# Six gates of each first mixer as an exponential, a reciprocal and a product, with rotations moved and quarter-blocks cut

## The diff under test

Six gates of each first mixer (`gz` 0 and 1, `mz` 0 to 3) leave as `exp(-x)` into `mixed`. A new stage `gate` on VectorE adds one, takes the reciprocal and multiplies by the projection, which stays in its PSUM bank until then; the bank is kept out of the rotation of banks between the two. The gates `lz` stay with `Silu`. The rotations move: 4 to level 16, 0 and 1 around level 32, 2 to level 64, 3 and 4 of the list behind the first output of the delta rule, and ScalarE's copy of the first transposed probabilities waits for the last rotation. At level 64 of the solver, D and U are made and subtracted for one 64x64 quarter only. In the recurrence of the second block, each product is made for the two 64x64 blocks on the diagonal (level 64: for the one quarter), and VectorE's masked copy is made for each block (level 64: a plain copy of the quarter).

```diff
-        out += [..., proj("gz", 0), ("vT", l)]
+        out += [..., proj("gz", 0), ("vT", l), ("gate", l, "gz", 0)]
-                  8: (...), 16: ([("ukv", l, 1, 0)], [("ukv", l, 1, 1)]),
-                  32: (rots[0:3], rots[3:5]), 64: ([proj("mz", 0)], [("sc", f"m{l}", 0)])}
+                  8: (...), 16: ([("ukv", l, 1, 0)], [("ukv", l, 1, 1), rots[0]]),
+                  32: ([rots[1]], [proj("mz", 0)]), 64: ([rots[2]], [("sc", f"m{l}", 0)])}
-        out += [..., ("tri", l, 1, 1), ("trid", l, 1, 1)]
+        out += [..., ("tri", l, 1, 1), ("trid", l, 1, 1), ("gate", l, "gz", 1)]
-        out += [("gdn_u", l, 0), ("att", m, 0), ("sm", m, 0), proj("mz", 1), ("gdn_o", l, 0), ("gdn_u", l, 1), ("pt", m, 0)]
+        out += [("gate", l, "mz", 0), ("gdn_u", l, 0), ("att", m, 0), ("sm", m, 0), proj("mz", 1), ("gdn_o", l, 0), rots[3], rots[4], ("gdn_u", l, 1), ("pt", m, 0)]
-        out += [..., ("gdn_o", l, 1), ("sm", m, 1)]
+        out += [..., ("gdn_o", l, 1), ("sm", m, 1), ("gate", l, "mz", 1)]
-        out += [proj("mz", 2), ("gdn_n", l, 1), ("parts", f"h{l}", "c", "a")]
+        out += [proj("mz", 2), ("gdn_n", l, 1), ("gate", l, "mz", 2), ("parts", f"h{l}", "c", "a")]
-        out += [("pt", m, 2), ("att", m, 3), ("pv", m, 2), ...]
+        out += [("pt", m, 2), ("att", m, 3), ("gate", l, "mz", 3), ("pv", m, 2), ...]
...
-            return [(slice(0, P), slice(0, P))] if s == LEVELS[-1] else [(slice(d, d + 64), slice(d, d + 64)) for d in (0, 64)]
+            if s == LEVELS[-1]:
+                lower, upper = slice(64, P), slice(0, 64)
+                return [(upper, lower)] if flip else [(lower, upper)]
+            return [(slice(d, d + 64), slice(d, d + 64)) for d in (0, 64)]
...
+                    if st[2] in ("gz", "mz"):
+                        kept.add(new.bank[st])
...
-                    copy(mixed[:, i:i + 2, :], st, src, ("gate", l, name, j), func=ACT.Silu)
+                    if name == "lz":
+                        copy(mixed[:, i:i + 2, :], st, src, ("gate", l, name, j), func=ACT.Silu)
+                    else:
+                        copy(mixed[:, i:i + 2, :], st, src, ("gate_e", l, name, j), func=ACT.Exp, scale=-1.0)
...
+                    if (name[0], hp) == ("m", 0):
+                        ac.wait_ge(*at(("qp", int(name[1]), 3)))
...
+            def st_gate(st):
+                _, l, name, j = st
+                i = GATES[name] + 2 * j
+                g = ("proj", l, name, j)
+                m = mixed[:, i:i + 2, :]
+                dv.wait_ge(*at(("gate_e", l, name, j)))
+                TS(m, m, 1.0, None, ALU.add).then_inc(*dv.mark())
+                dv.wait_ge(*dv.last())
+                eng.reciprocal(m, m).then_inc(*dv.mark())
+                dv.wait_ge(*dv.last())
+                TTs(m, ps(g, 2, S), m, ALU.mult).then_inc(*dv.mark(("gate", l, name, j), frees=g))
...
# the recurrence, TensorE and VectorE
-                        ins = mm(b[:, i * P:i * P + P], hk[:, h, n * P:n * P + P], hX[:, h, n * P:n * P + P])
+                        if s == LEVELS[-1]:
+                            ins = mm(b[0:64, i * P + 64:i * P + P], hk[:, h, n * P:n * P + 64], hX[:, h, n * P + 64:n * P + P])
+                            continue
+                        for d in (0, 64):
+                            c = n * P + d
+                            ins = mm(b[d:d + 64, i * P + d:i * P + d + 64], hk[:, h, c:c + 64], hX[:, h, c:c + 64])
...
-                    mask = over(C(f"level{s}").bitcast(U32), 4)
-                    eng.copy_predicated(ST[:, 4 * g:4 * g + 4, :], mask, ps(gk, 4, P)).then_inc(*dv.mark(("ST",), frees=gk))
+                    if s == LEVELS[-1]:
+                        eng.tensor_copy(ST[0:64, 4 * g:4 * g + 4, 64:P], ps(gk, 4, P)[0:64, :, 64:P]).then_inc(*dv.mark(("ST",), frees=gk))
+                        dv.wait_ge(*dv.last())
+                        continue
+                    for d in (0, 64):
+                        rows_, cols = slice(d, d + 64), slice(d, d + 64)
+                        mask = over(C(f"level{s}")[rows_, cols].bitcast(U32), 4)
+                        eng.copy_predicated(ST[rows_, 4 * g:4 * g + 4, cols], mask, ps(gk, 4, P)[rows_, :, cols]).then_inc(
+                            *dv.mark(("ST",), frees=gk))
                     dv.wait_ge(*dv.last())
```

More of the change, by code:

```diff
@@ L145 @@
 PAIRS = DFF // 256
-LABEL = dict(pt="pv", gdn_u="gdn_o", gdn_w="gdn_o", gdn_n="gdn_o", sc="att")
+LABEL = dict(gate="proj", pt="pv", gdn_u="gdn_o", gdn_w="gdn_o", gdn_n="gdn_o", sc="att")
 def ffn_of(st):
@@ L165, in schedule @@
         out += [proj("gk", 1), ("l2", l, 0), proj("gv", 0), ("silu", l, 1), ("decay", l), proj("lz", 0), proj("gv", 1)]
-        out += [("decay_b", l), ("l2", l, 1), proj("lz", 1), ("silu", l, 2), ("mla_norm", l), proj("gz", 0), ("vT", l)]
+        out += [("decay_b", l), ("l2", l, 1), proj("lz", 1), ("silu", l, 2), ("mla_norm", l), proj("gz", 0), ("vT", l), ("gate", l, "gz", 0)]
         out += [("gdn_a", l, n) for n in range(2)]
@@ L169, in schedule @@
         beside = {2: ([("uq", l, 0)], [("uq", l, 1)]), 4: ([("uq", l, 2)], [("uq", l, 3)]),
-                  8: ([("ukv", l, 0, 0)], [("ukv", l, 0, 1)]), 16: ([("ukv", l, 1, 0)], [("ukv", l, 1, 1)]),
-                  32: (rots[0:3], rots[3:5]), 64: ([proj("mz", 0)], [("sc", f"m{l}", 0)])}
-        out += [("tri", l, 0, 1), ("trid", l, 0, 1), proj("gz", 1), ("tri", l, 1, 1), ("trid", l, 1, 1)]
+                  8: ([("ukv", l, 0, 0)], [("ukv", l, 0, 1)]), 16: ([("ukv", l, 1, 0)], [("ukv", l, 1, 1), rots[0]]),
+                  32: ([rots[1]], [proj("mz", 0)]), 64: ([rots[2]], [("sc", f"m{l}", 0)])}
+        out += [("tri", l, 0, 1), ("trid", l, 0, 1), proj("gz", 1), ("tri", l, 1, 1), ("trid", l, 1, 1), ("gate", l, "gz", 1)]
         m = f"m{l}"
@@ L176, in schedule @@
                 out += [("tri", l, n, s)] + beside[s][n] + [("trid", l, n, s)]
-        out += [("gdn_u", l, 0), ("att", m, 0), ("sm", m, 0), proj("mz", 1), ("gdn_o", l, 0), ("gdn_u", l, 1), ("pt", m, 0)]
-        out += [("sc", m, 1), ("gdn_w", l), ("gdn_n", l, 0), ("att", m, 1), ("pv", m, 0), ("gdn_o", l, 1), ("sm", m, 1)]
-        out += [proj("mz", 2), ("gdn_n", l, 1), ("parts", f"h{l}", "c", "a")]
+        out += [("gate", l, "mz", 0), ("gdn_u", l, 0), ("att", m, 0), ("sm", m, 0), proj("mz", 1), ("gdn_o", l, 0), rots[3], rots[4], ("gdn_u", l, 1), ("pt", m, 0)]
+        out += [("sc", m, 1), ("gdn_w", l), ("gdn_n", l, 0), ("att", m, 1), ("pv", m, 0), ("gdn_o", l, 1), ("sm", m, 1), ("gate", l, "mz", 1)]
+        out += [proj("mz", 2), ("gdn_n", l, 1), ("gate", l, "mz", 2), ("parts", f"h{l}", "c", "a")]
         out += [("pt", m, 1), ("att", m, 2), ("pv", m, 1), ("sm", m, 2), ("parts", f"h{l}", ("b", 0)), proj("mz", 3)]
-        out += [("pt", m, 2), ("att", m, 3), ("pv", m, 2), ("sm", m, 3), ("parts", f"h{l}", ("b", 1))]
+        out += [("pt", m, 2), ("att", m, 3), ("gate", l, "mz", 3), ("pv", m, 2), ("sm", m, 3), ("parts", f"h{l}", ("b", 1))]
         o = ("outp", f"h{l}", 16)
@@ L616, in ps, with quarters @@
             return v
-        def quarters(s):
-            return [(slice(0, P), slice(0, P))] if s == LEVELS[-1] else [(slice(d, d + 64), slice(d, d + 64)) for d in (0, 64)]
+        def quarters(s, flip=False):
+            if s == LEVELS[-1]:
+                lower, upper = slice(64, P), slice(0, 64)
+                return [(upper, lower)] if flip else [(lower, upper)]
+            return [(slice(d, d + 64), slice(d, d + 64)) for d in (0, 64)]
         def bcast(ap, n):
@@ L898, in st_proj @@
                     feature_major(st, st, wv, [(c, P) for c in range(0, n, P)], KD, [xh, xl])
+                    if st[2] in ("gz", "mz"):
+                        kept.add(new.bank[st])
+            def st_gate(st):
+                kept.discard(new.bank[("proj", *st[1:])])
             def st_lru(st):
@@ L1005, in st_trid @@
                     for h in range(4):
-                        for at_rows, at_cols in quarters(s):
+                        for at_rows, at_cols in quarters(s, True):
                             o = b[at_rows, h * P:h * P + P][:, at_cols]
@@ L1210, in st_pv @@
                 if (name[0], hp) == ("m", 0):
-                    kept.clear()
+                    kept.discard(new.bank[("o", int(name[1]), 0)])
             def down(st, i, ts, ks, used=False):
@@ L1454, in _ @@
             PEX = dict(lru_b=None, lru_c=None, silu=None, decay_b=st_decay_b, vT=st_vT, norm=st_norm, ab=st_ab, abt=st_abt, parts=None, hg_n=st_hg_n, proj=st_proj, lru=st_lru, decay=st_decay, l2=st_l2, mla_norm=st_mla_norm,
-                       gdn_a=st_gdn_a, tri=st_tri, trid=st_trid, gdn_u=st_gdn_u, gdn_w=st_gdn_w, gdn_n=st_gdn_n, sc=st_sc, gdn_o=st_gdn_o, uq=st_uq, rot=st_rot, ukv=st_ukv, att=st_att, sm=None, pt=st_pt, pv=st_pv,
```

(6 more changed lines are left out.)

## What the kernel has to compute

```python
o_a = rmsnorm(o_a, gdn_out_norm).reshape(B, S, GDN_WIDTH) * jax.nn.silu(gz)        # 512 wide
o_b = causal_block_attention(qf, kf, vm) * jax.nn.silu(mz)                         # 1024 wide
o_c = rg_lru(u, ...) * jax.nn.silu(lz)                                             # 512 wide
mixed = jnp.concatenate([o_a, o_b, o_c], axis=-1)
return x + mixed @ w_out
...
# within gated_delta_rule: a unit lower triangular system for each chunk of 64
sol = lax.linalg.triangular_solve(a_mat, rhs, left_side=True, lower=True, unit_diagonal=True)
...
# within hgrn2_recurrence, for each chunk of 64
scores = jnp.einsum('bhtd,bhsd,bhtsd->bhts', q_, k_, decay)
```

## The kernel as it stood

| | |
|---|---|
| median of 3 runs | 1659.18 us (1657.63 to 1662.73) |
| the profiled execution | 1661.63 us, span 1659.9 us, mean granted TensorE clock 0.985 |
| TensorE (PE) busy | 1590.7 us, 96% |
| VectorE (DVE) busy | 1031.9 us, 62% |
| ScalarE (ACT) busy | 894.0 us, 54% |
| the chain that ended last | PE 78%, DVE 11%, ACT 8%, issue 1%, DMA 1% |

### Its profile

How to read it: one execution, slowest core, us unless ns; L and a number is a source line. 1 busy time by engine, 2 the same in 40 slices (tenths; PEclk the granted TensorE clock), 3 DMA queues, 4 the chain that set the end, 5 groups by cost and what they waited for, 6 DMA issues and landing times.

```text
span 1659.9 us, 24422 instructions
## 1 busy us (share of the span) xinstructions
PE 1590.7 (96%) x10098; PEld 1379.4 (83%) x10098; DVE 1031.9 (62%) x1585; ACT 894.0 (54%) x1420; POOL 64.3 (4%) x58
## 2 busy tenths in 40 slices
PE   7999989998998999999999999989999999999999
PEld 7989877998887778889988888879888888678887
DVE  6877674897756655555685654555655555765544
ACT  4986473596555546445536544444554446754442
POOL 0013000011200000000000000000000001000000
PEclk9999999999999999999999999999999999999999
DMA  6634224452412565555422665644565553245652
GB/s 223 190 94 142 77 77 152 141 178 62 150 61 93 191 227 181 190 187 161 151 95 79 206 195 182 191 120 146 180 225 179 178 177 128 77 153 183 197 178 101
DMA packets 205695, 253.06 MB, mean 152 GB/s; under 512 B 19216, under 2 KB 185360, under 8 KB 205456
## 3 DMA queue, kind: packets, MB, share of 16 engines
q1 hardware_dynamic: 205584, 251.50, 47.6%
HBM read 250.43 MB, written 1.05 MB: 152 GB/s over the span
## 4 chain that ended last, share of the span: by engine, by line
PE 78%; DVE 11%; ACT 8%; issue 1%; DMA 1%; SPq 0%; POOL 0%; DVEq 0%; ACTq 0%; POOLq 0%
PE bank L799 76%; ACT arena L1482 4%; DVE weights_rest L2029 3%; DVE arena L2177 2%; ACT weights_high L1482 2%; PE bank L1257 1%; ACT L1477 1%; ACT L1482 1%; DMA ring<-in_w_in 1%; PE bank L856 1%; DVE xT_rest L2422 1%; PE bank L1191 0%; DVE x L2391 0%; PE bank L836 0%; DVE arena L2282 0%
## 5 line engine op out<-in xcount | busy, mean ns | idle before, releaser
L2029 DVE TENSOR_TENSOR weights_rest<-ring,weights_high 128x1024 fp32r<-128x1024 f32 (+3 forms) x414 | 476.4, 1195 | 172.6 <-ACT weights_high L1482 171.0
L1482 ACT ACTIVATE weights_high<-ring 128x1024 fp32r<-128x1024 f32 (+3 forms) x414 | 400.1, 1020 | 133.1 <-PE bank L799 115.2
L799 PE MATMUL bank<-weights_high,xT_high 128*128 128x512 f32 (+2 forms) x880 | 334.3, 384 | 8.8 <-DVE xT_rest L2422 3.5
L799 PE MATMUL bank<-weights_high,xT_rest 128*128 128x512 f32 (+2 forms) x816 | 305.9, 375 | 0.0
L1482 ACT ACTIVATE arena<-bank 128x512 f32<-128x512 f32 (+5 forms) x313 | 142.3, 476 | 284.1 <-PE bank L799 275.7
L799 PE MATMUL bank<-xT_high,weights_high 128*128 128x256 f32 (+1 forms) x944 | 278.8, 295 | 5.2 <-DVE xT_rest L2123 2.5
L799 PE MATMUL bank<-xT_rest,weights_high 128*128 128x256 f32 (+1 forms) x944 | 271.9, 288 | 0.0
L799 PE MATMUL bank<-xT_high,weights_rest 128*128 128x256 f32 (+1 forms) x912 | 262.4, 288 | 0.0
L799 PE MATMUL bank<-weights_rest,xT_high 128*128 128x512 f32 (+2 forms) x696 | 260.5, 378 | 0.0
L799 PEld LDWEIGHTS bank<-weights_high,xT_high 128*128 128x128 f32 x880 | 165.9, 189 | 41.7 <-issue 5.4
L799 PEld LDWEIGHTS bank<-xT_high,weights_high 128*128 128x128 f32 (+1 forms) x944 | 184.5, 195 | 13.1 <-DVE weights_rest L2029 5.3
(11 more groups left out here) (186 smaller groups left out, 1956.6 us busy)
## 6 DMA issues: line engine op xcount, KB each, us to landing
ring<-in_w_in SPq DMA_DIRECT2D x36, 1024.0 KB, 5.3
ring<-in_ffn_w_gate SPq DMA_DIRECT2D x71, 512.0 KB, 4.0
ring<-in_ffn_w_up SPq DMA_DIRECT2D x71, 512.0 KB, 5.0
ring<-in_ffn_w_down SPq DMA_DIRECT2D x34, 1024.0 KB, 4.9
ring<-in_w_out SPq DMA_DIRECT2D x22, 1024.0 KB, 4.9
ring<-in_w_in_a SPq DMA_DIRECT2D x11, 1024.0 KB, 5.3
ring_more<-in_ffn_w_down SPq DMA_DIRECT2D x10, 1024.0 KB, 4.9
ring_more<-in_ffn_w_gate SPq DMA_DIRECT2D x17, 512.0 KB, 4.0
```

The source lines that it names most:

```text
L799: return eng.matmul(o, a, b, start=first, stop=last)
L1482: return eng.activation(dst, src, func, **kw_)
L2029: TTs(rest_slot(b)[:, part], raw_slot(b)[:, part], high_slot(key)[:, part].bitcast(F32), ALU.subtract).then_inc(*dv.mark(("rest", key, z)))
```

## Timing with the edit

Run time went up by 2.9%.

The changed kernel takes 1707.74 us (median of four, 1706.88 to 1708.49), against 1658.88 us before: a ratio of 1.029, 95% interval 1.0272 to 1.0308. It is 49 us slower.

The account below looks back on a forecast made before the run. TensorE, busy for 96% of the span, was taken as the bound. Gains of 6 us a layer, 12 us for two, plus 6 us in the second mixer's recurrence made -18 us: 1641 us, range 1626 to 1657.

Parts of the forecast that it names:

- The gates on VectorE: First mixers: 18 VectorE operations of 128x512 a layer, reciprocals among them, charged 3 us a layer for stages made late.
- held banks add little: First mixers: PSUM banks kept for the gates were expected to cost little; no figure was given.
- The rival: Reciprocal of 4 us or more holds up solver and softmax; TensorE empties: 10 us a layer lost, about 1668 us; slower 0.11.
- Table loads: First mixers' softmax: the exponential shares its table, so loads of 1.28 us leave the chain of waits; 2 us a layer.
- Rotations and the quarter of the last level: First mixers' solver: spread rotations return a 2.78 us wait and slow stretch, about 5 us a layer; smaller records save 2.
- The recurrence of the second mixer: Second mixer: smaller records save TensorE 11 us; half counted, 6 us, as VectorE with two copies may become the bound.

## Afterwards

### Why the prediction was wrong

The forecast was 1641 us, a gain of 18 us, and the kernel came out at 1707.74 us. Point by point:

- **The gates on VectorE: the step that failed.** The prediction charged 3 us a layer for stages made late behind the reciprocal, and said that "held banks add little". Measured, the six gates of each layer cost 62 us in all, 31 us a layer: with only the gates put back on ScalarE as `Silu`, the kernel took 1645.76 us in place of 1707.74. This is the main cause, and it has two parts. (1) The reciprocal of 128x512 took 3353 ns, twelve times, on an engine that works through its queue in order and that the solver and the softmax wait for: with an operation of 427 ns in its place alone, 1676.93 us, so 31 us. (2) A bank kept out of the rotation comes back with its old age, so TensorE's next group took it and waited for VectorE: with the bank put last in the order alone, 1685.65 us, so 22 us. Both edits together gave 1652.14 us, 56 us less. In the trace of the changed kernel TensorE waits 53.1 us for the gate's last product. Over the first block it idles 47.5 us longer than with `Silu` back, and it is busy 11.5 us longer for the same products, at a mean granted clock of 0.94 in place of 0.98.
- **What is left of the 62 us.** With both edits the kernel is still 6.4 us slower than with `Silu`. TensorE waits there 6.8 us for the solver's matrix in place of 0.9. Three short operations on VectorE and fewer free banks remain; which of the two costs more wasn't tried.
- **The rival was named, with too small a price.** The prediction's way to the slower side was a reciprocal of 4 us or more, 10 us a layer, about 1668 us. (Its terms don't give that sum: 10 us in place of 3 in each layer makes 1655.) The reciprocal took 3.35 us, short of that condition, and the price was 31 us a layer all the same. The held bank is one part: before one projection TensorE waited 9.16 us for a bank, of which the gate's own three operations are 4.5 us and the rest is softmax work that stood ahead of them on VectorE. But with the bank put last the gates still cost 40 us, 20 us a layer, so the reciprocal in VectorE's queue alone is worth more than the prediction allowed.
- **Table loads: the waits fell as forecast.** The prediction counted 2 us a layer for the loads that leave the chain of waits. In the first block they fell from 39 to 23 (1283 ns each), 20.5 us of ScalarE. The two waits of TensorE around the first softmax of a layer were 2.20 and 3.38 us with `Silu` back, and 0.92 and 1.42 us in the kernel with both edits, 3.2 us less in each layer. No run takes the loads away and leaves the rest as it was, so this isn't shown to be the loads' work alone; the gates' costs were far larger. The Trainium skill ("ScalarE: Activation LUTs", "What ACT_TABLE_LOAD costs") gives the same 1283 ns for a load; the trace agrees. The drain of about 1380 ns that the same section adds to each switch doesn't show in it: before the change a load starts at 217.52 us, 0.02 us behind ScalarE's last operation, and the next operation at 218.81.
- **Rotations and the quarter of the last level: the sum fits, in part by luck.** Forecast: 5 and 2 us a layer, 14 us for two layers. With the gates on `Silu` the first block ended 14.2 us earlier. But the stretch from the solver to the first softmax, where the forecast had them, gave 4.4 us in the first layer (105.8 us long before, 101.4 with `Silu` back) and 5.4 us in the second (105.5 and 100.1 us), 9.8 us in place of 14. The mechanism was right: the wait of 2.78 us is gone in both layers, and in the first the granted clock is 1.00 in place of 0.83 from 165 to 185 us. In the second layer 32 products of 128 columns became 32 of 64, and TensorE's busy time for the two kinds fell by 2.1 us, the 2 us forecast for the quarter; what came out smaller there is the rotations' part. The rest of the 14.2 us lies where nothing was forecast: behind that stretch the first layer lost 4.1 us again, with a new wait of 2.14 us, and the second gained 4.9. Another wait of the first layer, at 118 us, grew from 2.26 to 3.95 us. In all the first layer ended 2.7 us earlier, and the second added 11.5.
- **The recurrence of the second mixer.** Forecast: 6 us, half of the 11 us that TensorE saves, as VectorE "may take over as the bound". TensorE's busy time for these products fell by 7.4 us, not 11 (19.9 us for 168 of 128 columns, against 12.5 us for 312 of 64). VectorE did take over: two copies of 444 ns take longer than one of 746, and over the last levels it was busy for 18.07 of 19 us, while TensorE's granted clock fell to 0.82. The recurrence came out 1.9 us ahead, and 1.6 us of that went again in the products behind it, which ran at a granted clock of 0.52 where the kernel before had 1.00. The prediction had no term for that; its cause stays open.

### What to carry to other kernels

Before work is moved to an engine that is idle for a third of the time, as VectorE was here, look at what stands behind it in that engine's queue: in a serial stretch, each operation delays all later results. A buffer that is held back and then returned before its last reader is done should come back as the newest of its pool: here that gave 22 us. Take the duration of an operation from a row of its own size, or measure it first, when the sum hangs on it.

### What the runs showed of the hardware

A reciprocal of 128x512 in float32 on VectorE took 3353 ns each time (3352 to 3354), 8.0 times the 419 ns of the addition of a constant on the same tile; the small ones of 128x2 took about 158 ns and don't show it. That fits the Trainium skill ("VectorE: DVE Perf Modes", "First, the fixed hardware budget"), which calls it an iterative divide with a repeat count of 8.

A wait of TensorE costs more than itself. After a wait of 6.37 us the granted clock was 0.50 from 193.25 to 196.10 us and 1.00 behind it, the two levels of 1.2 and 2.4 GHz; products of 256 columns took 0.41 us there and started 0.21 us apart, then 0.28 us and 0.12 us apart. Over the first block the changed kernel, against the one with `Silu` back, lost 11.5 us in this way on top of 47.5 us of idle time.

A wait of the same length doesn't always cost the same. Behind the recurrence of the second block TensorE waits 2.8 us in the kernel before and in the one with `Silu` back; the eight products that follow took 1.91 us at a granted clock of 1.00 in the first, and 3.47 us at 0.52 in the second.
